# Reordering the stages of the Strassen up-projection, and the side engines' queues, in a fused decoder layer

## The chip, the cores and the metric

One core of one Trainium2 chip. The metric is the device time of one execution in microseconds (us), here the median of three runs. Each engine has a queue of its own and takes it in order; what one engine makes for another is handed over by semaphores. In rows of the profile PE is TensorE, DVE is VectorE, ACT is ScalarE, POOL is GpSimd and SP is SyncE, which issues all the DMAs.

## The reference

One layer of a decoder for 1024 prompt rows and 64 sampled rows: a parallel mLSTM and a sliding-window attention, merged and projected, and then the MLP, which is all that the change is about:

```python
x = x + merged @ w_out
xn2 = rmsnorm(x, norm_mlp)
x = x + jnp.square(jax.nn.relu(xn2 @ w_up)) @ w_down      # D = 1024, D_FF = 4096
y = rmsnorm(x, norm_final)
```

## The kernel before

**Precision.** Operands are split in two float32r parts, "hi" (rounded by ScalarE) and "lo" (the rest, made by VectorE or GpSimd by subtraction), and a product is three matmuls: hi x hi, hi x lo, lo x hi. So each operand needs a rounding, then a rest, before TensorE may use it.

**The two loops.** The MLP's two products of the prompt rows are done by Strassen-Winograd: 7 products P1 to P7 of half-size blocks in place of 8. The forms of the left side are A11, A12, A22, S1 to S4, of the right side B11, B12, B21, B22, T1 to T4 (`FORM_OF` names the pair of each product: P1 is A11 x B11, P2 is A12 x B21, P3 is S4 x B22, P5 is S1 x T1, P7 is S3 x T3 and so on). The sampled rows are computed apart by plain products.

*The up loop* runs over 16 groups g of 256 columns of `w_up`. TensorE does eight stages per group: P1 to P7, 12 matmuls of 512 columns each, and `N`, the sampled rows (16 of 256 columns); behind one of them come two small transposes (`turn_sampled`). The first group has an order of its own (`UP_FIRST`), the others have `UP_LATER`. ScalarE rounds the weights of the next group (`round_up_b` in two halves, `round_up_t` for the T forms) as soon as the stages that read the old ones are done; GpSimd makes the rests of B (`rest_up_b`, tile `ub_lo`), VectorE those of T (`rest_up_t`), and VectorE forms T (`sum_up`). VectorE also joins the products into the four blocks of the hidden layer (`join`, in the order of `JOIN_LATER`), and squares them (`squared`); GpSimd then forms S1 to S4 of the group (`sum_hidden`), and SyncE stores the seven forms (`store_hidden`, 1.79 MB). `up_dma(g + 1)` reloads `raw` when the sums and rests of the group before have been made.

*The down loop* runs over 8 blocks b, each of two groups. A full block has the stages P1, P2, P3, P5, P6, P4, P7, each of four products q of 6 matmuls, whose results go through a ring of seven banks of PSUM; the last block has half of the left side, and `last_down` follows it. The sampled rows use the eighth bank twice per block: a first sum of eight matmuls (B11 ahead of P2 and B21 behind it), and a second one (B12 and B22) behind P3. VectorE adds them up with `add_sampled(b, 0)` and `add_sampled(b, 1)`, and TensorE waits for the first add before it writes the bank again:

```python
dn_stage(b, "P3")
pe.wait_ge(n_rv, 2 * b + 1)
sampled_part(b, "B12", True, False)
sampled_part(b, "B22", False, True).then_inc(n_mm, 1)
```

P1 and P2 are copied out of PSUM by ScalarE (`copy_product`) into two buffers `cbuf` and added by GpSimd (`add_copy`), so a copy waits for the add two before it; the other products are added by VectorE (`add_stage`). In ScalarE's queue of a block the order is: rounding of A22, a copy of P1, rounding of T3, the other copies of P1, the four copies of P2, and then `round_a(b, "S3")`. In GpSimd's it is: adds of P1, the rest of B12 (tile `w_lo`), adds of P2, and then the rests of A11, A12, B11 and B21 for the next block. GpSimd's rest of B12 waits for VectorE's sum T3, and this waits for P7 of the block before.

**Ahead of the down loop** the slots of the left forms lie over what the up loop reads: A11 and A12 over the S2 form of x (free after P6), S4 and A22 over S3 (free after P7), S1 and S3 over S4 (free after P3); the loads of the accumulators `acc1` and `acc2` wait for P5. SyncE issues them in a fixed order, behind the store of group 14 and the two halves of `w_down`'s first block.

**The order on each engine is written out by hand,** and counts go with it: `rounded_forms` and `dve_forms` list the order in which ScalarE and VectorE make the forms, and every wait is for a place in these lists.

Of the kernel before, what the change touches and what calls it, by code (L numbers as in the profile page):

```python
# [5 lines left out]
F32 = mybir.dt.float32  # L6
F32R = mybir.dt.float32r
I32 = mybir.dt.int32
ALU = mybir.AluOpType
# [37 lines left out]
NG = FF // WCOLS  # L47
# [50 lines left out]
A_FORMS = ("A11", "A12", "A22", "S1", "S2", "S3", "S4")  # L98
T_FORMS = ("T2", "T1", "T3", "T4")
UP_FIRST = ("P1", "P2", "P4", "N", "P7", "P6", "P5", "P3")  # L100
UP_LATER = ("P1", "N", "P2", "P3", "P6", "P5", "P7", "P4")
UP_BANK = {x: n for n, x in enumerate(UP_FIRST)}
JOIN_FIRST = ("C11", "U2", "U3", "C21", "C22", "U4", "C12")
JOIN_LATER = ("C11", "U2", "U4", "C12", "U3", "C22", "C21")
HID_FIRST = ("11", "21", "22", "12")
HID_LATER = ("11", "12", "22", "21")
SUM_ORDER = ("S1", "S3", "S2", "S4")
DN_STAGES = ("P1", "P2", "P3", "P5", "P6", "P4", "P7")
DN_LAST = ("P1", "P2", "P3", "P5", "P6", "P7", "P4")
# [34 lines left out]

def rounded_forms():

    out = [(x, 0) for x in ("B1", "B2", "A11", "A12", "smp", "S4", "T1", "T2", "T4", "T3", "A22", "S1")]
    for b in range(NBLK):
        out += [("A22", b), ("T3", b)] if b else []
        out += [("S3", b)] + ([("S2", 0)] if b == 0 else [])  # L150
        if b + 1 < NBLK:
            out += [(x, b + 1) for x in ("A11", "smp", "A12", "S4", "B1", "B2", "T1", "S1", "T2", "S2", "T4")]
    return out


def dve_forms():

    out = [(x, 0) for x in ("B11", "A11", "A12", "+T1", "+T2", "+T4", "B21", "smp")]
    for b in range(NBLK):
        first = b == 0  # L160
        out += [(x, b) for x in ("+T3", "B22", "T4")] + ([(x, 0) for x in ("T1", "T2", "S4")] if first else [])
        out += [("T3", b), ("A22", b)] + ([("S1", 0)] if first else []) + ([("S2", 0)] if first else []) + [("S3", b)]
        if b + 1 < NBLK:
            out += [(x, b + 1) for x in ("smp", "+T1", "S4", "+T2", "T1", "S1", "+T4", "T2", "S2")]
    return out
# [113 lines left out]
def layer_kernel(nc, x_prompt, x_sample, state_C, state_n, state_m, cache_k, cache_v, norm_attn, w_in, b_gate,  # L279
# [22 lines left out]
    with ctx:  # L302
# [459 lines left out]
        def _(sp):  # L762
# [263 lines left out]
            sp.dma_start(acc1[:, :, :], x2_dram[0:HB].rearrange("i p c -> p i c")).then_inc(x2_back, 16)  # L1026
            sp.dma_start(acc2[:, :, :], x2_dram[HB:2 * HB].rearrange("i p c -> p i c")).then_inc(x2_back, 16)
            sp.dma_start(acc8[0:NS, :], x2_dram[NT - 1, 0:NS, :]).then_inc(x2_back, 16)
            load_a(0, "S1")
            load_a(0, "S3")  # L1030
            sp.wait_ge(u_mm, up_made(LAST, "P7"))
            load_a(0, "S4")
            load_a(0, "A22")
            store_hidden(LAST)
            sp.wait_ge(hid_out[0], 16 * NBLK)
            sp.wait_ge(hid_out[1], 16 * NBLK)
# [29 lines left out]
        def _(pe):  # L1066
# [548 lines left out]
            for g in range(1, NG):  # L1615
                for name in UP_LATER:
                    up_stage(g, name)
                    if name == "P3":
                        turn_sampled(g)
            for b in range(NBLK):  # L1620
                dn_stage(b, "P1")
# [15 lines left out]
        def _(act):  # L1637
# [414 lines left out]
            def keep_first(g):  # L2052

                act.wait_ge(u_mm, up_made(g, "P1"))
                if g == 0:
                    act.wait_ge(x2_out, 16 * NT)
                    act.wait_ge(norm_xn, 2 * NT)
                else:
                    act.wait_ge(u_join, joined_at(g - 1, "U2"))
                nc.scalar.activation(tmp[:, 0, :], bank[UP_BANK["P1"]][:, :], ACT.Copy).then_inc(u_p1, 1)  # L2060

            def second_rows(g):
# [63 lines left out]
            for g in range(1, NG):  # L2126
                round_up_t(g, True)
                keep_first(g)
                second_rows(g)
                if g + 1 < NG:  # L2130
                    round_up_b(g + 1, 0)
                    round_up_b(g + 1, 1)
                keep_sampled(g)
                if g + 1 < NG:
                    round_up_t(g + 1, False)
            act.wait_ge(u_mm, up_made(LAST, "P3"))
            round_b(0, 0)
            round_b(0, 1)
            round_a(0, "A11")
            round_a(0, "A12")  # L2140
            act.wait_ge(u_mm, up_made(LAST, "P4"))
            round_smp(0)
            round_a(0, "S4")
# [7 lines left out]
            for b in range(NBLK):  # L2151
                if b:
                    round_a(b, "A22")
                    copy_product(b, "P1", 0)
                    round_t(b, "T3")
                    for q in range(1, 4):
                        copy_product(b, "P1", q)
                for q in range(4):
                    copy_product(b, "P2", q)
                if b == 0:  # L2160
                    act.wait_ge(n_mm, 1)
                round_a(b, "S3")
                if b == 0:
                    round_a(0, "S2")
                if b + 1 == NBLK:
                    break
                round_a(b + 1, "A11")
                round_smp(b + 1)
                round_a(b + 1, "A12")
                round_a(b + 1, "S4")  # L2170
                round_b(b + 1, 0)
                round_b(b + 1, 1)
                round_t(b + 1, "T1")
                round_a(b + 1, "S1")
                round_t(b + 1, "T2")
                round_a(b + 1, "S2")
                round_t(b + 1, "T4")
# [8 lines left out]
        def _(dve):  # L2186
# [488 lines left out]
            def join(g, name):  # L2675

                product, other = {"C11": ("P2", None), "U2": ("P6", None), "U3": ("P7", "U2"), "C21": ("P4", "U3"),
                                  "C22": ("P5", "U3"), "U4": ("P5", "U2"), "C12": ("P3", "U4")}[name]
                dve.wait_ge(u_mm, up_made(g, product))
                if other is None:  # L2680
                    dve.wait_ge(u_p1, g + 1)
                else:
                    dve.wait_ge(u_join, joined_at(g, other))
                if name == "C11" and g >= 2:
                    dve.wait_ge(hid_out[g % 2], 16 * (g // 2))
                if name == "C21" and 0 < g < LAST:
                    dve.wait_ge(u_s, 4 * (g - 1) + 2)
                src = tmp[:, 0, :] if other is None else joint(g, other)
                nc.vector.tensor_tensor(joint(g, name), bank[UP_BANK[product]][:, :], src, ALU.add).then_inc(u_join, 1)
# [92 lines left out]
            join(0, "C12")  # L2782
            squared(0, "12")
            for g in range(1, NG):
                if g >= 2:
                    join(g - 1, "C21")
                    squared(g - 1, "21")
                    rest_up_t(g, False)
                rest_up_t(g, True)
                sampled_up(g)  # L2790
                join(g, "C11")
                squared(g, "11")
                if g + 1 < NG:
                    sum_up(g + 1, ("T1", "T3", "T2", "T4"))
                else:
                    dve.wait_ge(d_rnd, ROUNDED["B1", 0])
                    nc.vector.tensor_tensor(b1_first[:, :, :], dn_raw("B11"), dn_w("B11", False).bitcast(F32),
                                            ALU.subtract).then_inc(d_dve, 1)
                join(g, "U2")
                join(g, "U4")  # L2800
                join(g, "C12")
                squared(g, "12")
                if g + 1 == NG:
                    rest_a(0, "A11")
                join(g, "U3")
                join(g, "C22")
                squared(g, "22")
            rest_a(0, "A12")
            nc.vector.memset(acc8[NS:P, :], 0.0)
            join(LAST, "C21")  # L2810
            squared(LAST, "21")
# [6 lines left out]
            for b in range(NBLK):  # L2818
                sum_t(b, "T3")
                rest_b(b, "B22")  # L2820
                rest_t(b, "T4")
                if b == 0:
                    rest_t(0, "T1")
                    rest_t(0, "T2")
                    rest_a(0, "S4")
                rest_t(b, "T3")
                add_sampled(b, 0)
                add_stage(b, "P3")
                rest_a(b, "A22")
                if b == 0:  # L2830
                    rest_a(0, "S1")
                add_sampled(b, 1)
                if b == 0:
                    dve.wait_ge(hid_out[1], 16 * NBLK)
                    rest_a(0, "S2")
                add_stage(b, "P5")
                rest_a(b, "S3")
                if b + 1 == NBLK:
                    break
                rest_smp(b + 1)  # L2840
                add_stage(b, "P6")
                sum_t(b + 1, "T1")
                rest_a(b + 1, "S4")
                if b == 0:
                    dve.wait_ge(lowered, 1)
                add_stage(b, "P4")
                sum_t(b + 1, "T2")
                rest_t(b + 1, "T1")
                rest_a(b + 1, "S1")
                add_stage(b, "P7")  # L2850
                sum_t(b + 1, "T4")
                rest_t(b + 1, "T2")
                rest_a(b + 1, "S2")
# [324 lines left out]
```

## Time and profile before

| what | value |
|---|---|
| median of three runs | 1691.79 us (1690.52 to 1695.26) |
| profiled execution, its time | 1691.79 us |
| its span, first to last instruction | 1690.0 us |
| mean granted clock of TensorE | 0.987 |
| TensorE busy | 1625.9 us (96%) |
| VectorE busy | 1067.4 us (63%) |
| ScalarE busy | 600.7 us (36%) |
| GpSimd busy | 541.9 us (32%) |

Busy shares are over the whole span; a stage has to be looked up in its own stretch. In rows of a timeline the first number is the start, the second the duration, both in us; "x4" means four instructions merged in one row; brackets at the end of a row give the idle time of the engine ahead of it and what ended it. In rows of stretches the numbers behind the engines' busy times are the granted clock, the DMA share and GB/s. The up loop's groups 1 to 15 run to 1293.6 us of the span, the down loop's block 0 from there to 1360.4, and block 2 begins at 1403.63.

### The profile page before, as it was taken

Reading aid. Unit: us, or ns where it says so; the run is one execution under the profiler, and the core shown is the slowest. Engines: PE = TensorE matmul, PEld = TensorE weight load, DVE = VectorE, ACT = ScalarE, POOL = GpSimd, SP = SyncE. Lnnn points to the kernel's source line nnn. Section 1 sums busy time; section 2 is a strip of 40 time slices with the busy share of each in tenths; the row PEclk is TensorE's granted clock in tenths of the full one; section 3 lists DMA queues with packets and bytes.
Section 4 is the critical chain, followed back from the end, with each engine's and each line's share of the span. In section 5 each row is a group of like instructions: output and inputs, shape, how many; then the busy total and the mean of one; then the engine's idle time right before and its main releaser. Section 6 shows DMA issues by size and latency. Waiting matters only on the chain.

```text
span 1690.0 us, 23816 instructions
## 1 busy us (share of the span) xinstructions
PE 1625.9 (96%) x9377; PEld 1408.4 (83%) x9377; DVE 1067.4 (63%) x1618; ACT 600.7 (36%) x1274; POOL 541.9 (32%) x409
## 2 busy tenths in 40 slices
PE   9999999999999999999998799999998899999996
PEld 8998998999998899889887588888886677777774
DVE  5413323442155345663637988888886688888888
ACT  6423333332245333552305422222222444444422
POOL 3002001100002100210003555566661466666664
PEclk9999999999999999999999899999999899999998
DMA  6115354453312123112423143333336444444312
GB/s 216 52 35 131 61 71 92 67 71 42 56 27 50 42 51 70 26 26 46 148 50 125 56 150 137 137 137 134 124 130 253 166 130 135 137 137 138 123 40 106
DMA packets 158345, 165.93 MB, mean 98 GB/s; under 512 B 83722, under 2 KB 129810, under 8 KB 156186
## 3 DMA queue, kind: packets, MB, share of 16 engines
q1 hardware_dynamic: 158232, 164.41, 34.9%
q8 instruction: 75, 1.23, 0.3%
q14 instruction: 38, 0.30, 0.1%
HBM read 121.46 MB, written 44.63 MB: 98 GB/s over the span
## 4 chain that ended last, share of the span: by engine, by line
PE 71%; DVE 9%; issue 3%; POOL 3%; DMA 2%; ACT 2%; SPq 1%; DVEq 0%; POOLq 0%; ACTq 0%
PE bank L1123 28%; PE bank L1532 18%; PE bank L1571 7%; PE bank L1475 5%; PE bank L1068 2%; DVE a_lo_S L2709 2%; PE bank L1497 2%; DVE t_f L2733 2%; PE bank L1309 2%; POOL e L3108 2%; PE bank L1279 1%; DMA raw<-in_w_in 1%; DVE acc L2760 1%; POOL w_lo L3121 1%; DMA a_f_S<-hid_dram 1%
## 5 line engine op out<-in xcount | busy, mean ns | idle before, releaser
L1123 PE MATMUL bank<-xT_hi,w_hi 128*128 128x384 f32 (+1 forms) x1008 | 194.2, 334 | 0.7 <-ACT w_hi L1650 0.7
L1123 PE MATMUL bank<-xT_hi,w_lo 128*128 128x384 f32 (+1 forms) x1008 | 186.2, 326 | 0.0
L1123 PE MATMUL bank<-xT_lo,w_hi 128*128 128x384 f32 (+1 forms) x1008 | 186.1, 326 | 0.0
L1123 PEld LDWEIGHTS bank<-xT_hi,w_hi 128*128 128x128 f32 x1008 | 166.5, 188 | 5.2 <-issue 3.9
L2202 DVE TENSOR_TENSOR w_lo<-raw,w_hi 128x1024 fp32r<-128x1024 f32 (+1 forms) x54 | 70.4, 1304 | 157.2 <-ACT w_hi L1650 157.0
L1123 PEld LDWEIGHTS bank<-xT_lo,w_hi 128*128 128x128 f32 x1008 | 168.7, 188 | 0.0
L1123 PEld LDWEIGHTS bank<-xT_hi,w_lo 128*128 128x128 f32 x1008 | 168.7, 188 | 0.0
L3041 POOL TENSOR_SCALAR_AFFINE_SELECT pT<-pT 128x512 f32<-128x512 f32 x32 | 22.4, 700 | 308.4 <-ACT pT L1845 308.4
L1532 PE MATMUL bank<-xT_hi,w_hi 128*128 128x512 f32 x256 | 101.7, 397 | 4.1 <-issue 4.1
L1532 PE MATMUL bank<-xT_lo,w_hi 128*128 128x512 f32 x256 | 101.4, 396 | 0.0
L1729 ACT ACTIVATE sig<-bank 128x384 f32<-128x384 f32 (+1 forms) x72 | 34.0, 473 | 172.8 <-PE bank L1123 172.7
L3053 POOL TENSOR_TENSOR ub_lo<-raw,w_hi 128x1024 fp32r<-128x1024 f32 x32 | 90.2, 2840 | 12.5 <-ACT w_hi L2017 12.4
L2627 DVE TENSOR_TENSOR up_f<-raw 128x512 f32<-128x512 f32 x32 | 82.2, 2609 | 0.0
L1532 PE MATMUL bank<-sx_hi,w_hi 128*128 128x512 f32 x192 | 77.8, 405 | 3.2 <-issue 3.2
L3088 POOL TENSOR_TENSOR hst<-tmp,hst 128x512 f32<-128x512 f32 x15 | 40.1, 2675 | 125.8 <-DVE tmp L2695 125.2
L1650 ACT ACTIVATE w_hi<-raw 128x1024 fp32r<-128x1024 f32 (+1 forms) x54 | 60.3, 1116 | 52.5 <-DMA raw<-in_w_out 44.6
L2025 ACT ACTIVATE w_hi<-up_f 128x1536 fp32r<-128x1536 f32 (+1 forms) x32 | 33.9, 1061 | 125.3 <-PE bank L1532 125.3
L1571 PE MATMUL bank<-t_hi,a_hi_S 128*128 128x512 f32 x180 | 72.1, 400 | 5.4 <-DVE a_lo_S L2709 5.4
L1532 PE MATMUL bank<-sx_lo,w_hi 128*128 128x512 f32 x192 | 76.4, 398 | 0.0
L2760 DVE TENSOR_TENSOR acc<-bank,acc 128x512 f32<-128x512 f32 x96 | 62.4, 683 | 20.5 <-PE bank L1571 20.3
L1571 PE MATMUL bank<-t_hi,a_lo_S 128*128 128x512 f32 x180 | 72.7, 404 | 0.0
L1571 PE MATMUL bank<-t_lo,a_hi_S 128*128 128x512 f32 x180 | 72.0, 400 | 0.0
(369 smaller groups left out, 3930.7 us busy)
## 6 DMA issues: line engine op xcount, KB each, us to landing
hid_dram<-hst SPq DMA_DIRECT2D x15, 1792.0 KB, 5.7
raw<-in_w_in SPq DMA_DIRECT2D x64, 256.0 KB, 4.6
raw<-in_w_up SPq DMA_DIRECT2D x16, 1024.0 KB, 5.3
a_f_S<-hid_dram SPq DMA_DIRECT2D x29, 512.0 KB, 3.7
a_f_A<-hid_dram SPq DMA_DIRECT2D x24, 512.0 KB, 3.8
raw<-in_w_in SPq DMA_DIRECT2D x9, 1024.0 KB, 5.8
raw<-in_w_down SPq DMA_DIRECT2D x8, 1024.0 KB, 5.2
b_f<-in_w_down SPq DMA_DIRECT2D x8, 1024.0 KB, 7.7
```

What stands on the lines that cost most here:

```text
L1123: last = nc.tensor.matmul(out, lhsT, rhs, start=(step == 0), stop=(step == 3 * KT - 1))
L1475: last = nc.tensor.matmul(bank[m % out_ring(m)][0:rows_of(i), :], lhsT, w[:, b % 2, g * 512:(g + 1) * 512], start=(step == 0), stop=(step ...
L1532: last = nc.tensor.matmul(out[:, :], up_form(w, k, w_rest), x_form(x, k, x_rest), start=(k == 0 and n == 0), stop=(k == 3 and n == 2))
L1571: last = nc.tensor.matmul(bank[m % RING_D][:, :], (a_lo if a_low else a_hi)[a][:, sub, q * P:(q + 1) * P], dn_w(w, w_low, b)[:, sub, :], s ...
L1650: nc.scalar.activation(w_hi[:, b % 2, at], raw[:, b % 2, at], ACT.Copy)\
L1729: nc.scalar.activation(sig[:, m % 2, 0:cn], src[:, 0:cn], ACT.Tanh, scale=0.5).then_inc(free_a, 1)
L2025: nc.scalar.activation(w_hi[:, 1, a * HT:b * HT], up_f[:, a:b, :, :].rearrange("p n k c -> p (n k c)"), ACT.Copy).then_inc(u_th, 1)
L2202: ins = nc.vector.tensor_tensor(w_lo[:, b % 2, at], raw[:, b % 2, at], w_hi[:, b % 2, at].bitcast(F32), ALU.subtract)
L2627: nc.vector.tensor_tensor(v[name], x, y, ALU.subtract).then_inc(u_sum, 1)
L2760: nc.vector.tensor_tensor(v, src, v, ALU.add).then_inc(d_rv, 1)
L3053: nc.gpsimd.tensor_tensor(ub_lo[:, at], raw[:, 0, at], w_hi[:, 0, at].bitcast(F32), ALU.subtract).then_inc(u_bl, 1)
L3088: nc.gpsimd.tensor_tensor(s1, a21, a22, ALU.add).then_inc(u_s, 1)
```

## The change

The stages of the up loop's later groups get another order (P6, P5, P7 ahead of P2, P3), the joins and squares follow it, and the queues of ScalarE and VectorE are rearranged. In the up loop ScalarE rounds the second half of B after the T forms, VectorE subtracts T4's rest first, and makes the other T rests at the end. In the last group A11 and A12 are rounded and their rests made ahead of the last joins, and SyncE loads S4 and A22 ahead of S1 and S3. In the down loop VectorE makes the rests of A22, T3, (in block 0) S1 and S3 ahead of the first sampled add, and ScalarE rounds S4 of the next block behind B1 and B2. The counting lists `rounded_forms` and `dve_forms` follow. No instruction is added or removed.

```diff
-UP_LATER = ("P1", "N", "P2", "P3", "P6", "P5", "P7", "P4")
+UP_LATER = ("P1", "N", "P6", "P5", "P7", "P2", "P3", "P4")
-JOIN_LATER = ("C11", "U2", "U4", "C12", "U3", "C22", "C21")
+JOIN_LATER = ("U2", "U4", "U3", "C22", "C11", "C12", "C21")
-HID_LATER = ("11", "12", "22", "21")
+HID_LATER = ("22", "11", "12", "21")
@@ SyncE, loads ahead of the down loop
-            load_a(0, "S1")
-            load_a(0, "S3")
             sp.wait_ge(u_mm, up_made(LAST, "P7"))
             load_a(0, "S4")
             load_a(0, "A22")
+            sp.wait_ge(u_mm, up_made(LAST, "P3"))
+            load_a(0, "S1")
+            load_a(0, "S3")
             store_hidden(LAST)
@@ TensorE
-                    if name == "P3":
+                    if name == "P2":
                         turn_sampled(g)
@@ ScalarE, keep_first
-                    act.wait_ge(u_join, joined_at(g - 1, "U2"))
+                    act.wait_ge(u_join, joined_at(g - 1, "C11" if g > 1 else "U2"))
@@ ScalarE, up loop
                 if g + 1 < NG:
                     round_up_b(g + 1, 0)
-                    round_up_b(g + 1, 1)
+                    round_up_t(g + 1, False)
+                else:
+                    round_a(0, "A11")
+                    round_a(0, "A12")
                 keep_sampled(g)
                 if g + 1 < NG:
-                    round_up_t(g + 1, False)
+                    round_up_b(g + 1, 1)
             act.wait_ge(u_mm, up_made(LAST, "P3"))
             round_b(0, 0)
             round_b(0, 1)
-            round_a(0, "A11")
-            round_a(0, "A12")
@@ ScalarE, down loop
-                round_a(b + 1, "S4")
                 round_b(b + 1, 0)
                 round_b(b + 1, 1)
+                round_a(b + 1, "S4")
@@ VectorE, join
-                if name == "C11" and g >= 2:
+                if name == "U4" and g >= 2:
                     dve.wait_ge(hid_out[g % 2], 16 * (g // 2))
@@ VectorE, up loop
             for g in range(1, NG):
+                rest_up_t(g, True)
                 if g >= 2:
                     join(g - 1, "C21")
                     squared(g - 1, "21")
-                    rest_up_t(g, False)
-                rest_up_t(g, True)
                 sampled_up(g)
-                join(g, "C11")
-                squared(g, "11")
+                join(g, "U2")
                 if g + 1 < NG:
                     sum_up(g + 1, ("T1", "T3", "T2", "T4"))
-                else:
-                    (rest of B11 for the down loop, tile b1_first)
-                join(g, "U2")
                 join(g, "U4")
-                join(g, "C12")
-                squared(g, "12")
-                if g + 1 == NG:
-                    rest_a(0, "A11")
                 join(g, "U3")
                 join(g, "C22")
                 squared(g, "22")
-            rest_a(0, "A12")
+                if g + 1 < NG:
+                    rest_up_t(g + 1, False)
+                else:
+                    rest_a(0, "A11")
+                    rest_a(0, "A12")
+                join(g, "C11")
+                squared(g, "11")
+                join(g, "C12")
+                squared(g, "12")
+            (rest of B11 for the down loop, tile b1_first)
             nc.vector.memset(acc8[NS:P, :], 0.0)
@@ VectorE, down loop
+                rest_a(b, "A22")
                 rest_t(b, "T3")
+                if b == 0:
+                    rest_a(0, "S1")
+                rest_a(b, "S3")
                 add_sampled(b, 0)
                 add_stage(b, "P3")
-                rest_a(b, "A22")
-                if b == 0:
-                    rest_a(0, "S1")
                 add_sampled(b, 1)
                 if b == 0:
                     dve.wait_ge(hid_out[1], 16 * NBLK)
                     rest_a(0, "S2")
                 add_stage(b, "P5")
-                rest_a(b, "S3")
```

## Rows read from the trace of the kernel before

**Rows 1.** page, part 1 (busy us of each engine) and part 2 (granted clock in 40 slices)

```profile
PE 1625.9 (96%) x9377; PEld 1408.4 (83%) x9377; DVE 1067.4 (63%) x1618; ACT 600.7 (36%) x1274; POOL 541.9 (32%) x409
...
PEclk9999999999999999999999899999999899999998
```

**Rows 2.** stretches, one group of the up loop; us, then busy us (x instructions) per engine

```profile
1101.90:1123.72 21.82, 21.82 (x104) 17.80 (x103) 19.18 (x20) 5.39 (x7) 12.71 (x7) 1.00 0.35 133
```

**Rows 3.** stretches: block 0 of the down loop, then block 1

```profile
1293.60:1360.36 66.76, 50.93 (x184) 39.14 (x185) 51.67 (x54) 26.99 (x31) 22.91 (x9) 0.87 0.59 206
1360.36:1403.63 43.27, 42.87 (x185) 34.46 (x184) 37.81 (x38) 19.25 (x22) 28.59 (x13) 1.00 0.43 134
```

**Rows 4.** waits of TensorE from 1345 to the end: total us, times, longest

```profile
PE bank L1582 <- POOL w_lo L3121: 4.4, 7, 2.0
```

**Rows 5.** timeline, up loop: TensorE (N, P2, P3), ScalarE, GpSimd

```profile
1274.41 0.28 PE L1497 MATMUL bank<-w_hi,hs 128*128 128x256 f32 x1
...
1276.32 0.39 PE L1532 MATMUL bank<-xT_hi,w_hi 128*128 128x512 f32 x1
...
1279.12 0.40 PE L1532 MATMUL bank<-sx_hi,w_hi 128*128 128x512 f32 x1
...
1260.27 1.06 ACT L2017 ACTIVATE w_hi<-raw 128x1024 fp32r<-128x1024 f32 x1 [4.24 <-PE bank L1532]
...
1258.72 5.65 POOL L3053 TENSOR_TENSOR ub_lo<-raw,w_hi 128x1024 fp32r<-128x1024 f32 x2
```

**Rows 6.** DMA issues, with the us to landing: page, and the one at 1285.42

```profile
raw<-in_w_up SPq DMA_DIRECT2D x16, 1024.0 KB, 5.3
...
a_f_A<-hid_dram SPq DMA_DIRECT2D x1, 512.0 KB, 8.6
```

**Rows 7.** timeline of ScalarE, hand-over

```profile
1294.47 1.99 ACT L2079 ACTIVATE a_hi_A<-a_f_A 128x1024 fp32r<-128x1024 f32 x2
...
1311.49 1.06 ACT L2079 ACTIVATE a_hi_S<-a_f_S 128x1024 fp32r<-128x1024 f32 x1 [14.73 <-DMA a_f_S<-hid_dram]
```

**Rows 8.** timeline of VectorE and TensorE, hand-over and block 0

```profile
1296.16 1.22 DVE L2709 TENSOR_TENSOR a_lo_A<-a_f_A,a_hi_A 128x1024 fp32r<-128x1024 f32 x1
...
1297.43 0.79 PE L1571 MATMUL bank<-w_hi,a_hi_A 128*128 128x512 f32 x1 [3.83 <-DVE a_lo_A L2709]
...
1300.46 0.40 PE L1571 MATMUL bank<-b_first,a_hi_A 128*128 128x512 f32 x1
...
1308.35 0.42 DVE L2747 TENSOR_TENSOR smp<-smpf,smp 128x256 fp32r<-128x256 f32 x1
...
1335.06 0.79 PE L1571 MATMUL bank<-t_hi,a_hi_S 128*128 128x512 f32 x1 [5.43 <-DVE a_lo_S L2709]
...
1341.20 0.43 PE L1571 MATMUL bank<-t_hi,a_lo_S 128*128 128x512 f32 x1
```

**Rows 9.** timeline of GpSimd, block 2

```profile
1406.19 3.45 POOL L3121 TENSOR_TENSOR b_lo<-b_f,b_hi 128x1024 fp32r<-128x1024 f32 x1 [7.84 <-DVE t_f L2733]
...
1422.38 6.03 POOL L3108 TENSOR_TENSOR acc<-cbuf,acc 128x512 f32<-128x512 f32 x4
```

**Rows 10.** timeline of ScalarE, block 2

```profile
1426.49 1.05 ACT L2079 ACTIVATE a_hi_S<-a_f_S 128x1024 fp32r<-128x1024 f32 x1
```

**Rows 11.** timeline of TensorE, block 2: the second sampled product

```profile
1422.57 0.47 PE L1582 MATMUL bank<-w_hi,smp 128*128 128x512 f32 x1 [0.39 <-POOL w_lo L3121]
```

**Rows 12.** timeline of VectorE, block 2

```profile
1407.29 3.43 DVE L2709 TENSOR_TENSOR a_lo_S<-a_f_S,a_hi_S 128x1024 fp32r<-128x1024 f32 x1
...
1417.59 0.68 DVE L2768 TENSOR_TENSOR acc<-bank,acc 128x512 f32<-128x512 f32 x1
...
1422.83 1.92 DVE L2709 TENSOR_TENSOR a_lo_A<-a_f_A,a_hi_A 128x1024 fp32r<-128x1024 f32 x1
```

**Rows 13.** timeline of TensorE and ScalarE, last block

```profile
1635.20 0.77 PE L1582 MATMUL bank<-w_hi,smp 128*128 128x512 f32 x1 [1.99 <-POOL w_lo L3121]
...
1639.10 0.62 ACT L2079 ACTIVATE a_hi_S<-a_f_S 128x512 fp32r<-128x512 f32 x1
```

More of the change, by code:

```diff
@@ L145, in rounded_forms @@
 def rounded_forms():
-    out = [(x, 0) for x in ("B1", "B2", "A11", "A12", "smp", "S4", "T1", "T2", "T4", "T3", "A22", "S1")]
+    out = [(x, 0) for x in ("A11", "A12", "B1", "B2", "smp", "S4", "T1", "T2", "T4", "T3", "A22", "S1")]
     for b in range(NBLK):
@@ L151, in rounded_forms @@
         if b + 1 < NBLK:
-            out += [(x, b + 1) for x in ("A11", "smp", "A12", "S4", "B1", "B2", "T1", "S1", "T2", "S2", "T4")]
+            out += [(x, b + 1) for x in ("A11", "smp", "A12", "B1", "B2", "S4", "T1", "S1", "T2", "S2", "T4")]
     return out
 def dve_forms():
-    out = [(x, 0) for x in ("B11", "A11", "A12", "+T1", "+T2", "+T4", "B21", "smp")]
+    out = [(x, 0) for x in ("A11", "A12", "B11", "+T1", "+T2", "+T4", "B21", "smp")]
     for b in range(NBLK):
@@ L161, in dve_forms @@
         out += [(x, b) for x in ("+T3", "B22", "T4")] + ([(x, 0) for x in ("T1", "T2", "S4")] if first else [])
-        out += [("T3", b), ("A22", b)] + ([("S1", 0)] if first else []) + ([("S2", 0)] if first else []) + [("S3", b)]
+        out += [("A22", b), ("T3", b)] + ([("S1", 0)] if first else []) + [("S3", b)] + ([("S2", 0)] if first else [])
         if b + 1 < NBLK:
@@ L2787, in _ @@
                     squared(g - 1, "21")
-                    rest_up_t(g, False)
-                rest_up_t(g, True)
                 sampled_up(g)
-                join(g, "C11")
-                squared(g, "11")
+                join(g, "U2")
                 if g + 1 < NG:
                     sum_up(g + 1, ("T1", "T3", "T2", "T4"))
-                else:
-                    dve.wait_ge(d_rnd, ROUNDED["B1", 0])
-                    nc.vector.tensor_tensor(b1_first[:, :, :], dn_raw("B11"), dn_w("B11", False).bitcast(F32),
-                                            ALU.subtract).then_inc(d_dve, 1)
-                join(g, "U2")
                 join(g, "U4")
-                join(g, "C12")
-                squared(g, "12")
-                if g + 1 == NG:
-                    rest_a(0, "A11")
                 join(g, "U3")
@@ L2807, in _ @@
                 squared(g, "22")
-            rest_a(0, "A12")
+                if g + 1 < NG:
[7 more added lines that the diff above has]
+                squared(g, "12")
+            dve.wait_ge(d_rnd, ROUNDED["B1", 0])
+            nc.vector.tensor_tensor(b1_first[:, :, :], dn_raw("B11"), dn_w("B11", False).bitcast(F32),
+                                    ALU.subtract).then_inc(d_dve, 1)
             nc.vector.memset(acc8[NS:P, :], 0.0)
```

## The prediction, made before the change was run

> **What bounds the kernel now.** I read the page first: over the whole span TensorE is busy 96%, no other engine passes 63%, and TensorE's granted clock is at full speed except in three slices [rows 1]. So time is lost only where TensorE waits, or where an idle stretch has brought its clock down; the reader should look for nothing else.
>
> Next, stretches of the two loops that the change reorders. In the up loop one group takes 21.82 us, all of it TensorE's, and VectorE is busy 19.18 of them [rows 2]. In the down loop a full block takes 43.27 us, 42.87 of them TensorE's [rows 3], and the five after it are alike; seven such waits on GpSimd's `w_lo` cost 4.4 us in total there [rows 4]. Both loops are packed: an order of the side engines can't make them faster, only slower. The one loose place between them is block 0, 66.76 us instead of 43.27 [rows 3], so 23.5 us is all that a better hand-over could win.
>
> **The up loop: costed at nothing.** TensorE does the same eight stages per group (P1, N, P6, P5, P7, P2, P3, P4), so its sum stays 21.82 us, if no wait ends late. The tightest is `N` of group g+1, for the rest of the second half of B. ScalarE may now round that half only after P3, the seventh stage, which ends one stage (1276.32 to 1279.12, 2.80 us [rows 5]) before the group does: at 21.8 - 2.8 + 0.1 = 19.1 it starts and takes 1.06 us [rows 5], GpSimd needs 2.8 us (5.65 for two) [rows 5], so it is there at 23.0; `N` comes at 21.8 + 2.8 = 24.6. Slack 1.6 us. What is late next is the reload of `raw`, which waits for that rest and now goes out at 1.3 us of the next group; at 5.3 us to landing [rows 6] the weights are there at 6.7, and the first user that counts, VectorE's sums behind U2, starts when P6, the third stage, is done (P1 2.8, `N` 1.9, P6 2.8 [rows 5]) and joined (0.9), at 8.4. Slack 1.7 us. The T forms for P6 are ready some 6 us ahead, bank readers more. If the cover of `N` were gone, each microsecond missed would cost 14 us over the groups. GpSimd's four sums start about 1.3 us later (VectorE now subtracts T4 ahead of C21) but lose less to VectorE beside them; I take them as finished at the same time.
>
> **The hand-over and block 0.** A11 and A12 are asked for earlier, but in SyncE's one queue they stand behind both halves of B as before (8.6 us to landing at 1285.42 [rows 6], so 1294.0), and ScalarE rounds them from 1294.5 [rows 7]. VectorE now waits for these ahead of C11, C12 and `b1_first`: from 1295.1 two rests (2.3), two joins and squares (2.7) and `b1_first` (1.2) put P1 at about 1301.3, not 1297.43 [rows 8]. That costs nothing by itself, as the sampled product behind P1 waits for `smp`, and what VectorE does until then is the same work in another order: about 1309, as before (1308.35 + 0.42) [rows 8]. From there it gets better: S4 is loaded ahead of S1 and S3, two loads of 1.3 us each, so its rounding, and the copies queued behind it on ScalarE, move from 1311.49 [rows 7] to about 1309; and S1's rest no longer stands behind the adds of P3, for which TensorE now waits 5.43 us at 1335.06 [rows 8]. Against that stands the wait of the next part, which comes in block 0 too: S3's rest is done about 1326, so the sampled product behind P3 starts near 1327, as it does now. Net I take the 5.43 us and a little, -5.6 us; ends -9 (all moves count) and 0 (the new wait eats it).
>
> **The down loop: the term that decides.** `rest_a(b, "S3")` on VectorE moves from behind the adds of P5 to ahead of `add_sampled(b, 0)`. TensorE, after P3, waits for exactly that add (`n_rv` at 2b+1, L1629) before it may overwrite the bank with the second sampled product. And ScalarE rounds S3 only after its four copies of P2, which go two at a time by way of GpSimd's adds, themselves queued behind GpSimd's `w_lo`. No line of that chain is moved. In block 2:
> - GpSimd: the adds of P2 run from 1422.38 on, straight behind `w_lo` [rows 9];
> - ScalarE: behind its last copy of P2, S3 is rounded from 1426.49 to 1427.54 [rows 10];
> - TensorE's sampled product starts at 1422.57 today [rows 11].
>
> New: 1427.54, plus S3's rest, plus the add 0.68 [rows 12] and 0.1 of hand-over. The rest is 1.92 us where the same shape meets GpSimd's 512-element adds (1422.83), 3.43 where a 1024-element GpSimd instruction runs (1407.29) [rows 12], and 1.22 where it meets nothing (1296.16 [rows 8]). Here the adds are what runs, so 1.92: TensorE goes on at 1430.24, 7.7 us later; ends 7.0 and 9.2. Queued behind VectorE's wait are the sampled add, four adds of P3 and those of P5; they wait for nothing else and run in the pause. A22's rest, moved ahead too, adds about 0.5 us to GpSimd's adds, but saves the same later in them (it ran beside the P2 adds); zero.
>
> The row of 3.43 shows that the two engines take turns by whole instructions: GpSimd's runs 1406.19 to 1409.64 [rows 9], and VectorE's ends 1.1 us after that. The Trainium skill (SBUF — State Buffer, Who interferes with whom) says so: an instruction of VectorE with two SBUF inputs against one of GpSimd that reads SBUF waits for all of it. By that, were GpSimd's 1024-element rest of A11 first, each block would take the 9.2.
>
> On top comes the clock. TensorE would idle 8 us in each block. After the 5.43 us idle at 1335.06, fourteen matmuls took until 1341.20, 6.14 us where 14 x 0.233 = 3.26 would do: 2.9 us lost, at 1.2 GHz; after 3.83 us idle, seven took 3.03 instead of 1.63: 1.4 lost [rows 8]. The new idle is nearer the first: 2.9. The Trainium skill (TensorE: Matmul & The Clock Gate, HAM oscillation — how this bites in real kernels) has this as a cost paid again in every round of a loop with such a gap; the trace shows it only for single gaps so far. A block then costs 7.7 + 2.9 = 10.6 more, and the blocks 1 to 6 have the same rows: 63.6 us. Ends: 6 x (7.0 + 1.4) = 50.4 and 6 x (9.2 + 2.9) = 72.6.
>
> In the last block the sampled product starts at 1635.20 and S3 is rounded from 1639.10 to 1639.72 [rows 13]; its rest is half as large, 1.3 us with a turn of GpSimd's between (0.6 would be half of the free 1.22; the end above is 2.9), plus 0.8: 1641.8, so +6.6. It has a slow clock there already. From there VectorE's chain of adds sets the end, and it moves as a whole: +6.6, ends 5 and 9.
>
> **Sum.** 0 - 5.6 + 63.6 + 6.6 = +64.6 us. The profiled execution took 1691.79 us (span 1690.0), which is also the median of the three, so 1756.4 us. All low ends give 1691.8 - 9 + 50.4 + 5 = 1738, all high ones 1691.8 + 0 + 72.6 + 9 = 1773.
>
> **Rivals.**
> 1. *Faster: the new wait is covered.* It has its place at L1629 and costs nothing only if S3's rounding ended by about 1419.8, 7.7 us earlier in block 2. Then just block 0 counts, -5.6 us: 1686; at the very best all 23.5: 1668. For it speaks only that TensorE's longer block might let ScalarE and GpSimd start ahead; against it, their chain begins with VectorE's T3 sum, which waits for P7 of the block before, the stage just ahead of P1, so a longer block gives no lead.
> 2. *A milder wait.* That the chain runs ahead partly, as the backlog of VectorE's adds goes away, and the clock costs the small term: 3 to 5 us a block, 1691.8 + 6 x 4 = 1716. Only the backlog left when P7 ends could give a lead, and T3's sum can't start before P7 does end, so little can come from it.
> 3. *The up loop also breaks.* If `N` or the reload is late by 1 us beyond its slack, 14 more: 1770. It needs an error of over 1.6 us in steps of 1 to 5 us each.
> 4. *No difference.* The 63.6 is gained back at the hand-over: there are only 23.5 to gain, so it can't be unless rival 2 holds too.
>
> **Chances.** Forecast 0.76; rival 1 0.06; rival 2 0.08; rival 3 0.08; no difference 0.02. The range runs from 1730 to 1785: the forecast's own ends 1738 and 1773, with rival 3 above and a little for phase of the clock. Slower by over 0.3% (5 us, about what a measurement tells from no change) in the forecast, rivals 2 and 3: 0.92; faster 0.06; within it 0.02.
>
> **What the changed profile would show.** In the down loop a block of 53 to 54 us with TensorE busy share near 80%; a wait of the second sampled product (L1582) on VectorE's `acc` (L2768) of about 8 us, eight times, with ScalarE's S3 rounding and VectorE's `a_lo_S` just ahead; matmuls 0.43 us apart behind each. In the up loop 21.8 us as before; if not, `N` waiting for `ub_lo` (L3053). At the hand-over P1 later by some 4 us, and the 5.4 us wait for `a_lo_S` gone. What would make me wrong: copies of P2 that end sooner after TensorE, or a rest of S3 found ready when P3 ends.

## The result and the profile after

The changed kernel takes 1753.28 us (median of four runs, 1749.05 to 1755.93), the kernel before in the same comparison 1692.07 us (1690.52 to 1695.26). The ratio is 1.0357, with a 95% interval of 1.033 to 1.0384: 61 us slower. The profiled execution took 1749.21 us (span 1747.5 us) against 1691.79 us (span 1690.0 us), 57.4 us more; the accounts below are made against these two.

The head of the page after, in answer to [rows 1]:

```profile
span 1747.5 us, 23816 instructions
...
PE 1637.4 (94%) x9377; PEld 1417.9 (81%) x9377; DVE 1025.0 (59%) x1618; ACT 602.8 (34%) x1274; POOL 508.1 (29%) x409
...
PEclk9999999999999999999998999999989989989888
```

As many instructions as before, and TensorE's busy share fell. VectorE and GpSimd are busy for 42 and 34 us *less*, so they did not become the limit. The stretches below place this in the up loop, where the same instructions take 2.9 and 2.2 us less in each of 15 groups (for example the two rests of B in 2.85 + 2.54 us, 5.66 before). I read this as the two engines standing in each other's way less often; no experiment separates it. Of the last eight slices, all in the down loop, five show a clock of 8, where the kernel before has one [rows 1].

Stretches of the kernel after: a group of the up loop, then the down loop from one second sampled product to the next (blocks 1 to 2, 2 to 3, 6 to 7); they answer to [rows 2, 3]. The second sampled product of a block is the one behind P3.

```profile
1101.30:1123.12 21.82, 21.82 (x103) 17.79 (x102) 16.29 (x20) 5.50 (x7) 10.54 (x7) 1.00 0.35 133
1379.89:1431.96 52.07, 44.26 (x185) 35.55 (x185) 36.90 (x38) 19.46 (x22) 28.00 (x14) 0.93 0.36 111
1431.96:1485.20 53.24, 45.43 (x184) 36.41 (x184) 36.92 (x38) 19.45 (x22) 28.00 (x14) 0.92 0.35 109
1643.26:1692.45 49.19, 38.71 (x148) 29.71 (x149) 31.63 (x38) 14.27 (x19) 25.29 (x14) 0.85 0.22 75
```

The up loop is at 21.82 us, packed as before. A block of the down loop went from 43.27 to 52.07 and 53.24 us; the mean of the five intervals from block 1 to block 6 is 52.67. What TensorE waited for from 1280 us on, in answer to [rows 4]:

```profile
PE bank L1583 <- DVE acc L2770: 58.4, 8, 7.8
PE bank L1572 <- DVE b_first L2809: 8.6, 1, 8.6
...
PE bank L1572 <- DVE a_lo_S L2711: 1.6, 1, 1.6
```

Eight waits, one per block, 58.4 us in all, at the sampled product (L1583, one line lower than before) for VectorE's sampled add. The seven waits for GpSimd's `w_lo` no longer show: this rest still ends after P3 does, but well within the longer wait. Block 2, engine by engine. TensorE, in answer to [rows 11]:

```profile
1431.96 0.80 PE L1583 MATMUL bank<-w_hi,smp 128*128 128x512 f32 x1 [7.81 <-DVE acc L2770]
...
1436.82 0.63 PE L1572 MATMUL bank<-t_hi,a_hi_S 128*128 128x512 f32 x1
...
1437.61 0.39 PE L1572 MATMUL bank<-t_hi,a_lo_S 128*128 128x512 f32 x1
```

VectorE, in answer to [rows 12]:

```profile
1417.32 2.31 DVE L2711 TENSOR_TENSOR a_lo_A<-a_f_A,a_hi_A 128x1024 fp32r<-128x1024 f32 x1
...
1429.44 1.86 DVE L2711 TENSOR_TENSOR a_lo_S<-a_f_S,a_hi_S 128x1024 fp32r<-128x1024 f32 x1 [7.58 <-ACT a_hi_S L2080]
1431.22 0.68 DVE L2770 TENSOR_TENSOR acc<-bank,acc 128x512 f32<-128x512 f32 x1
1431.83 2.47 DVE L2762 TENSOR_TENSOR acc<-bank,acc 128x512 f32<-128x512 f32 x4
```

ScalarE, in answer to [rows 10], and GpSimd, in answer to [rows 9]:

```profile
1426.65 0.60 ACT L2119 ACTIVATE cbuf<-bank 128x512 f32<-128x512 f32 x1 [2.94 <-POOL acc L3110]
1427.87 0.60 ACT L2119 ACTIVATE cbuf<-bank 128x512 f32<-128x512 f32 x1 [0.62 <-POOL acc L3110]
1428.36 1.05 ACT L2080 ACTIVATE a_hi_S<-a_f_S 128x1024 fp32r<-128x1024 f32 x1
```

```profile
1416.60 6.42 POOL L3110 TENSOR_TENSOR e<-cbuf,e 128x512 f32<-128x512 f32 x3 [2.74 <-ACT cbuf L2119]
1422.98 2.36 POOL L3123 TENSOR_TENSOR w_lo<-raw,w_hi 128x1024 fp32r<-128x1024 f32 x1
1425.30 4.92 POOL L3110 TENSOR_TENSOR acc<-cbuf,acc 128x512 f32<-128x512 f32 x4
```

Read from GpSimd on: its `w_lo` ends at 1425.34, then its adds let ScalarE's last two copies of P2 go (1426.65, 1427.87), then S3 is rounded until 1429.41, VectorE, which has stood idle for 7.58 us, makes the rest in 1.86 us, adds the sampled sum in 0.68, and TensorE goes on. The four adds of P3 run merged (x4) behind it, as TensorE had finished P3 long before.

The hand-over and block 0 on TensorE, in answer to [rows 8], and the last block, in answer to [rows 13]:

```profile
1300.82 0.77 PE L1572 MATMUL bank<-w_hi,a_hi_A 128*128 128x512 f32 x1 [8.63 <-DVE b_first L2809]
...
1318.12 0.50 PE L1572 MATMUL bank<-b_hi,a_hi_S 128*128 128x512 f32 x1 [1.62 <-DVE a_lo_S L2711]
...
1327.63 0.50 PE L1583 MATMUL bank<-w_hi,smp 128*128 128x512 f32 x1 [3.75 <-DVE acc L2770]
...
1692.45 0.79 PE L1583 MATMUL bank<-w_hi,smp 128*128 128x512 f32 x1 [7.80 <-DVE acc L2770]
```

**Where the 57.5 us of span came from,** by the starts of the second sampled product in both traces. The up loop ends 1.4 us earlier (last matmul at 1291.81 and 1293.21); that need not be the change, since the traces below end it anywhere from 1291.3 to 1293.9 with the changed up loop and from 1291.6 to 1293.4 with the old one. In block 0 the product stands at 1327.63 and 1327.60, so the hand-over and the first part of block 0 cost 1.4. In block 1 it stands at 1379.89 and 1379.30, though that includes block 1's own longer wait: +0.6. The five intervals from block 1 to block 6 are 5 x 9.4 = 47.0 longer, the next, which ends at 1692.45 (1635.20 before), 9.6, and the tail 0.3: together 57.5.

### The profile page after: what moved, and what is told of

Its sections match the earlier page's. It is cut to its first block, busy times and chain, and to the rows that moved or that the text cites. A ratio compares the mean times of both kernels' runs of the same rounds, so it can differ in the third digit from the quotient of the medians.

```text
span 1747.5 us, 23816 instructions
## 1 busy us (share of the span) xinstructions
PE 1637.4 (94%) x9377; PEld 1417.9 (81%) x9377; DVE 1025.0 (59%) x1618; ACT 602.8 (34%) x1274; POOL 508.1 (29%) x409
## 4 chain that ended last, share of the span: by engine, by line
PE 77%; DVE 10%; POOL 5%; issue 4%; DMA 2%; ACT 2%; SPq 1%; DVEq 0%; POOLq 0%; ACTq 0%
PE bank L1124 35%; PE bank L1533 17%; PE bank L1572 7%; PE bank L1476 5%; PE bank L1069 3%; DVE a_lo_S L2711 2%; POOL e L3110 2%; DVE t_f L2735 2%; PE bank L1583 2%; PE bank L1498 2%; PE bank L1310 2%; PE bank L1280 1%; POOL acc L3110 1%; DVE acc L2762 1%; DMA a_f_S<-hid_dram 1%
## 5 line engine op out<-in xcount | busy, mean ns | idle before, releaser
L3055 POOL TENSOR_TENSOR ub_lo<-raw,w_hi 128x1024 fp32r<-128x1024 f32 x32 | 86.6, 2705 | 140.3 <-ACT w_hi L2018 140.2
L2711 DVE TENSOR_TENSOR a_lo_S<-a_f_S,a_hi_S 128x1024 fp32r<-128x1024 f32 (+1 forms) x32 | 61.7, 1930 | 52.9 <-ACT a_hi_S L2080 52.9
L3123 POOL TENSOR_TENSOR w_lo<-raw,w_hi 128x1024 fp32r<-128x1024 f32 x15 | 42.0, 2799 | 119.7 <-DVE t_f L2735 119.7
L1583 PE MATMUL bank<-w_hi,smp 128*128 128x512 f32 x32 | 17.4, 545 | 59.1 <-DVE acc L2770 58.4
```

What stands on the lines that cost most here:

```text
L1583: last = nc.tensor.matmul(bank[RING_D][:, :], smp[:, b % 2, 2 * sub + int(w[1]) - 1, :], dn_w(w, bool(low), b)[:, sub, :], start=(start an ...
L2711: nc.vector.tensor_tensor(a_lo[name][:, 0:n, :], a_f[name][:, 0:n, :], a_hi[name][:, 0:n, :].bitcast(F32), ALU.subtract).then_inc(d_dve, 1)
L3055: nc.gpsimd.tensor_tensor(ub_lo[:, at], raw[:, 0, at], w_hi[:, 0, at].bitcast(F32), ALU.subtract).then_inc(u_bl, 1)
L3123: nc.gpsimd.tensor_tensor(dn_w(name, True), dn_raw(name), dn_w(name, False).bitcast(F32), ALU.subtract).then_inc(d_pool, 1)
```

## The experiments

"Base" below is the kernel before, "changed" the kernel after. Each ratio is to base on the same chip, where its median was 1690.6 us (experiments 1 to 4), 1690.46 (5 to 8) or 1689.96 (9 and 10).

**1. Changed, with S3's rest put back.** `dve_forms` follows, here and below.

```diff
                 if b == 0:
                     rest_a(0, "S1")
-                rest_a(b, "S3")
                 add_sampled(b, 0)
...
                 add_stage(b, "P5")
+                rest_a(b, "S3")
```

> The changed kernel with one part undone: the rest of S3 stands behind the adds of P5 again. My theory (the wait of the second sampled product for an add that stands behind S3's rest is nearly all of the cost): the 7.8 us waits on VectorE's acc are gone, blocks go back to 43 to 44 us (A22's earlier rest may delay GpSimd's w_lo by 0.6 us, so 43.9), and block 0 keeps its gain: 1692 - 8 + 4, so about 1687 us, 1681 to 1692. Rival (the other moves of the down loop or the up loop's order bear a good part): over 1710 us, with the 52 us blocks partly left.

Measured: 1689.53 us, ratio 0.9992 (0.9983 to 1.0002), no difference from base: moving one line back takes all of the loss away. Its trace has no wait for the sampled add but one of 1.5 us in block 0. What the waits are now, and block 1 to 2 as a stretch:

```profile
PE bank L1583 <- POOL w_lo L3123: 11.5, 7, 3.4
PE bank L1572 <- DVE b_first L2809: 8.1, 1, 8.1
```

```profile
1371.10:1415.31 44.21, 42.86 (x184) 34.47 (x185) 37.24 (x37) 19.47 (x22) 27.49 (x14) 1.00 0.42 130
```

44.21 us, not 43.27: the wait for `w_lo` is 11.5 us where base has 4.4 [rows 4].

**2. Base, with S3's rest alone moved.**

```diff
                 rest_t(b, "T3")
+                rest_a(b, "S3")
                 add_sampled(b, 0)
...
                 add_stage(b, "P5")
-                rest_a(b, "S3")
```

> The kernel before with one part of the change alone: the rest of S3 ahead of the first sampled add. My theory: blocks of 52 to 53 us from block 1 on, 7.4 to 7.8 us more of waiting in each and 1.4 to 2.7 us of slow clock; block 0 3 to 4 us longer (S1's rest is pushed back too): 1692 + 56 + 4 + 9, about 1761 us, 1752 to 1767. Rival (it takes several moves together, as A22's rest beside it delays GpSimd and so ScalarE's copies): at most 1730 us.

Measured: 1747.24 us, ratio 1.0326 (1.0307 to 1.0344). Nearly the whole loss with the one move, yet 5 us under what I expected at the least. Two terms were too large: the wait, and block 0, which got hardly longer, not 3 to 4 us (the product of block 1 stands at 1386.18, 6.9 us later than in base, and 6.5 of this is its own longer wait). Its sampled product of block 2 and the stretch to it:

```profile
1438.49 0.80 PE L1582 MATMUL bank<-w_hi,smp 128*128 128x512 f32 x1 [6.86 <-DVE acc L2768]
```

```profile
1386.18:1438.49 52.31, 45.44 (x185) 36.40 (x185) 37.25 (x38) 19.48 (x23) 27.06 (x14) 0.92 0.36 111
```

The wait is 6.86 us, not 7.81: the other 0.95 us belongs to A22's rest, which is at its old place here (experiments 5 and 8 show this part alone). GpSimd's three adds ahead of `w_lo`, 6.42 us in the kernel after, show where it comes from:

```profile
1424.08 5.43 POOL L3108 TENSOR_TENSOR e<-cbuf,e 128x512 f32<-128x512 f32 x3 [2.74 <-ACT cbuf L2118]
```

**3. Changed, with S3's rest one place later.**

```diff
-                rest_a(b, "S3")
                 add_sampled(b, 0)
+                rest_a(b, "S3")
                 add_stage(b, "P3")
```

> The changed kernel with the rest of S3 one place later: behind the first sampled add, still ahead of the adds of P3 and P5. My theory (what costs is which reader of PSUM stands behind the rest, and how much TensorE has left to do before it needs that bank): the sampled product no longer waits, and TensorE next stands at the fourth product of P5, whose bank P3's first add must free: 25.3 + 0.7 against 25.1 us of the block, about 1 us, too short for the clock: 1692 - 8 + 7, about 1692 us, 1685 to 1699. Rival (a late rest of S3 holds up VectorE's whole queue, so the wait just moves with the adds of P3): still over 1735 us.

Measured: 1694.16 us, ratio 1.0021 (1.0012 to 1.0031). One place in the queue is worth 58 us (3.6 us over base in place of 61.2). VectorE still stands as long for S3's rounding, and the four adds of P3 behind it come as late, but TensorE has now the sampled product and three products of P5 to do in free banks:

```profile
1414.43 0.47 PE L1583 MATMUL bank<-w_hi,smp 128*128 128x512 f32 x1 [1.34 <-POOL w_lo L3123]
1421.02 0.50 PE L1572 MATMUL bank<-t_hi,a_hi_S 128*128 128x512 f32 x1 [0.32 <-DVE acc L2762]
```

At the fourth product of P5 it waits 0.32 us for P3's add, at full clock; I had put 1 us there.

**4. Changed, with ScalarE rounding S3 early.** VectorE's order is the changed one.

```diff
+                if b:
+                    round_a(b, "S3")
                 for q in range(4):
                     copy_product(b, "P2", q)
                 if b == 0:
                     act.wait_ge(n_mm, 1)
-                round_a(b, "S3")
+                    round_a(b, "S3")
```

> The changed kernel with VectorE's order untouched, and ScalarE's rounding of S3 ahead of its four copies of P2 (from block 1 on). My theory (the chain is copies of P2 by way of GpSimd's adds, then S3's rounding, then its rest): the rest can follow T3's at once, the 7.8 us waits vanish though VectorE's order is the changed one; S3's rest now meets GpSimd's w_lo and delays it by up to 1.6 us a block: about 1697 us, 1686 to 1704. Rival (VectorE's place for the rest is too early in itself): over 1735 us.

Measured: 1702.21 us, ratio 1.0062 (1.0045 to 1.0078). So VectorE's place for the rest is not too early in itself: it is too early for where ScalarE makes the rounding. It is 12.7 us slower than experiment 1. Of this 5.3 is a longer wait for `w_lo`, 16.8 us in seven, as `w_lo` itself takes 3.34 us with S3's rest beside it, not 2.37. Block 0, which the edit leaves as changed, keeps its wait of 3.8 us, with 12 matmuls at half the clock behind it:

```profile
PE bank L1583 <- POOL w_lo L3125: 16.8, 7, 2.9
PE bank L1572 <- DVE b_first L2811: 8.1, 1, 8.1
...
PE bank L1583 <- DVE acc L2772: 3.8, 1, 3.8
```

The rest is the clock in two of the later blocks. The waits of blocks 1 to 6 are alike (2.3 us), but behind those of blocks 2 and 4 seven or eight matmuls ran at half the clock and behind the others none. Two stretches from one such product to the next, blocks 1 to 2 and 2 to 3, with granted clocks of 1.00 and 0.96:

```profile
1375.92:1421.11 45.19, 42.87 (x184) 34.46 (x185) 38.33 (x39) 19.48 (x22) 28.42 (x14) 1.00 0.42 130
1421.11:1467.85 46.74, 44.42 (x184) 35.60 (x185) 37.27 (x39) 19.47 (x22) 28.35 (x14) 0.96 0.39 125
```

**5. Changed, with A22's and S3's rests back, S1's kept.**

```diff
-                rest_a(b, "A22")
                 rest_t(b, "T3")
                 if b == 0:
                     rest_a(0, "S1")
-                rest_a(b, "S3")
                 add_sampled(b, 0)
                 add_stage(b, "P3")
+                rest_a(b, "A22")
                 add_sampled(b, 1)
...
                 add_stage(b, "P5")
+                rest_a(b, "S3")
```

> The changed kernel with its up loop, hand-over and ScalarE's queue, but of VectorE's moves in the down loop only S1's rest in block 0 is kept: the rests of A22 and S3 stand behind the adds of P3 and P5 as in the kernel before. With S3's rest back alone the blocks took 44.2 us with a wait of 1.35 us for w_lo. My theory (A22's rest ahead of T3's meets GpSimd's adds and pushes w_lo back by 0.95 us a block): blocks of 43.27 us again, the wait 0.4, so 6 x 0.93 + about 1 in the last block less than with S3's rest back: about 1683 us, 1679 to 1686, faster than both kernels. Rival (the w_lo wait comes from the hand-over's other timing or ScalarE's order): no faster than with S3's rest back, 1689 us.

Measured: 1683.91 us, ratio 0.9963 (0.995 to 0.9975): faster than both kernels. The blocks are at 43.27 us again (the sampled product at 1369.10, 1412.37, 1455.63 us and so on) and the wait for `w_lo` at 0.4, so it was A22's rest that had made it longer.

**6. The same, with S1's rest back as well,** so that VectorE's down loop is base's.

> As the one before, with S1's rest in block 0 put back behind the adds of P3 too, so that VectorE's whole down loop is that of the kernel before. My theory (S1's rest ahead of the adds is the gain in block 0): TensorE waits 5 to 6 us for a_lo_S ahead of P5 of block 0 again, with up to 3 us of slow clock: 5 to 8 us more than with S1's rest moved, about 1690 us, 1687 to 1693. Rival (block 0 gains by the loads' order and ScalarE's earlier rounding): within 2 us of it, 1683 us.

Measured: 1689.69 us, ratio 0.9994 (0.9986 to 1.0003). Without S1's move there is no gain. Its block 0 waits for S1's rest at the start of P5:

```profile
1332.93 0.80 PE L1572 MATMUL bank<-t_hi,a_hi_S 128*128 128x512 f32 x1 [7.19 <-DVE a_lo_S L2711]
```

**7. As 5, with the joins of the last group ahead of the rests of A11 and A12.**

```diff
-                else:
-                    rest_a(0, "A11")
-                    rest_a(0, "A12")
                 join(g, "C11")
                 squared(g, "11")
                 join(g, "C12")
                 squared(g, "12")
+            rest_a(0, "A11")
+            rest_a(0, "A12")
```

> As the first of these, with the rests of A11 and A12 behind the last group's joins and squares of C11 and C12, so VectorE works while ScalarE waits for their loads, and the 8 us wait of P1 on b1_first shrinks to about 5. My theory (P1's late start is hidden: P3 waits for the rest of S4, whose load ends no sooner): the same as the first of these within 1.5 us. Rival (the late start is paid in full): 3 to 5 us faster than it.

Measured: 1682.51 us, ratio 0.995 (0.9938 to 0.9962). The wait of P1 is 6.6 us instead of 8.4, and the time 1.4 us less than in 5; the two intervals overlap. P1's late start is paid in small part, if at all.

**8. Base, with A22's rest alone moved.**

```diff
+                rest_a(b, "A22")
                 rest_t(b, "T3")
                 add_sampled(b, 0)
                 add_stage(b, "P3")
-                rest_a(b, "A22")
                 if b == 0:
                     rest_a(0, "S1")
                 add_sampled(b, 1)
```

> The kernel before with one part of the change alone: the rest of A22 ahead of T3's. My theory: w_lo 0.95 us later in each block, so 44.2 us blocks and 6 x 0.93 + 1.4 = 7 us more, less some 2 us in block 0, where A22's rest no longer stands ahead of S1's: about 1696 us, 1693 to 1699. Rival (the order of two rests on VectorE makes no difference, as VectorE has time to spare): 1690.6 us, within 1.

Measured: 1689.46 us, ratio 0.9997 (0.9989 to 1.0006). A miss, 3.5 us under my range. The rival's number came out (1.0 us under base), but not its reason: the order of the two rests does matter, and two effects cancel. The blocks are 44.20 us as expected, with 11.9 us of waits for `w_lo`. But block 0 gained far more than 2 us, because A22's rest (3.3 us there in base) had stood ahead of S1's, and P5 waits 0.51 us for S1's rest, not 5.43:

```profile
1326.46 0.50 PE L1571 MATMUL bank<-t_hi,a_hi_S 128*128 128x512 f32 x1 [0.51 <-DVE a_lo_S L2709]
```

**9. Base, with S1's rest alone moved.**

```diff
                 rest_t(b, "T3")
+                if b == 0:
+                    rest_a(0, "S1")
                 add_sampled(b, 0)
                 add_stage(b, "P3")
                 rest_a(b, "A22")
-                if b == 0:
-                    rest_a(0, "S1")
```

> The kernel before with one part of the change alone: in block 0 the rest of S1 stands ahead of the first sampled add and of P3's adds; up loop, hand-over, loads and all else as before. My theory (S1's rest was what P5 of block 0 waited for, behind adds that themselves wait for TensorE, and that is nearly all that the change gains there): the 5.4 us wait falls to under 3 us and its slow clock with it, 5 to 7 us less: about 1684.5 us, 1682 to 1687. Rival (the gain needs the earlier loads and the up loop's new order): 1690 us, within 1.5.

Measured: 1681.75 us, ratio 0.9949 (0.9935 to 0.9963): 8.2 us less, a little beyond the range I gave, as the whole wait went and not a half of it. In its trace S1's rest is done at 1322.03, and P5 starts at 1326.17 without a wait:

```profile
1319.72 2.31 DVE L2709 TENSOR_TENSOR a_lo_S<-a_f_S,a_hi_S 128x1024 fp32r<-128x1024 f32 x1
1326.17 0.39 PE L1571 MATMUL bank<-t_hi,a_hi_S 128*128 128x512 f32 x1
```

What `a_lo_S` still holds up is P6, which waits 0.50 us for S2's rest:

```profile
1332.43 0.50 PE L1571 MATMUL bank<-t_hi,a_hi_S 128*128 128x512 f32 x1 [0.50 <-DVE a_lo_S L2709]
```

**10. Experiment 7 once more, on one chip with 9.**

> The same kernel as joins_first once more, on the same chip as the kernel before with S1's rest alone moved, to set the two against each other. If up loop, hand-over and loads are worth nothing beyond S1's rest, the two agree within 1 us; if they are worth what the traces suggest (1.4 us at the hand-over, 2 us from the joins), this one is 2 to 3 us faster, at 1682 us.

Measured: 1680.42 us, ratio 0.994 (0.9928 to 0.9953); 1.3 us under experiment 9, with intervals that overlap, so between the two expectations and not decided. Counted from the end of its up loop, block 1's second sampled product comes 75.2 us later here and 77.5 us in experiment 9. Up loop, hand-over, load order and ScalarE's queue together, with the joins moved, are so worth 1 to 2 us, if anything. Two lines of S1's rest are nearly all of the gain, and one line of S3's rest the loss. This is the lowest median, about 9.5 us (0.6%) under base.

## Why the prediction was right, and where it was off

The forecast was 1756.4 us in 1730 to 1785; measured 1753.28. Step by step:

**What bounds the kernel.** Right: both loops packed, so the side engines could only lose there. After the change TensorE lost its time in the down loop at one wait and at the slow clock behind it.

**The up loop at nothing.** Right: 21.82 us, and no wait of TensorE from 990 us to the loop's end in either kernel (each waits once for `ub_lo` ahead of that, 1.5 us). Experiments 9 and 10, 1.3 us apart with and without its new order, do not speak against it.

**The hand-over and block 0, -5.6 us.** It came out at -5.4: block 1's product came 0.6 us later, less 7.4 of its own longer wait, plus the 1.4 by which the up loop's end was early. P1 moved to 1300.82 as worked out (1301.3), P3 began 2.0 us earlier, the wait for S1's rest was gone. But that the size fits so well is in part luck, as two terms that the prediction left out cancel. The old wait of 5.43 us took its slow clock with it, 2.9 us by the prediction's own count, less about 1.6 for the seven slow matmuls behind the new wait of 3.75 us: so the part behind the second sampled product gained 6.8 us, not 5.6. And the part up to it cost 1.4, not nothing: the product behind P1 was to come "as before" and did, at 1308.91 us of the span, but this is 17.1 us behind the last matmul of the up loop, where base has 15.6 ( experiments 7 and 10, with the joins ahead, 15.1 and 15.0). One cause was named too narrowly as well: the prediction puts P3's adds ahead of S1's rest. Experiment 8 shows that A22's rest, between those adds and S1's, was as large a part.

**The wait of the second sampled product, 7.7 us a block.** Right in mechanism and size: 7.81 - 0.39 = 7.42. Experiments 1 and 2 show that S3's place makes it, 3 that the bank behind the sampled add does, and 4 that ScalarE's queue ahead of S3's rounding does. Of its terms S3's rest took 1.86 us (1.92 taken), so it met adds, not a long instruction; the rule of the Trainium skill (SBUF — State Buffer, Who interferes with whom) would have given 9.2 us only had GpSimd's long rest been ahead, and it wasn't: ScalarE rounds A11 behind S3, and GpSimd started it at 1430.43, a microsecond after VectorE. I had set A22's effect on GpSimd's adds to zero, 0.5 us more early and as much less later. The zero was nearly right and both its parts were twice as large. In base these are the end of `w_lo` and the fourth copy of P2, which S3's rounding follows:

```profile
1420.02 2.40 POOL L3121 TENSOR_TENSOR w_lo<-raw,w_hi 128x1024 fp32r<-128x1024 f32 x1
1426.00 0.60 ACT L2118 ACTIVATE cbuf<-bank 128x512 f32<-128x512 f32 x1 [1.64 <-POOL acc L3108]
```

From the end of `w_lo` (1422.42) to the start of the rounding (1426.49) base takes 4.07 us, with A22's rest among the adds of P2. The kernel after takes 3.02 (1425.34 to 1428.36), 1.05 less, and against this its `w_lo` ends 0.95 us later after P3. Experiment 2 also takes 3.02 (1431.86 to 1434.88), though A22's rest was not moved there: it stands behind S3's in VectorE's queue, and so can't meet these adds. So the saving comes with S3's move, and A22's own move adds the full 0.95 us to the wait (6.86 without it, 7.81 with it).

**The clock, 2.9 us a block.** The mechanism was right, the term mis-sized. It took 52.67 - 43.27 - 7.42 = 2.0 us on average. Behind the waits of blocks 1 to 6 ran 6, 12, 7, 13, 8 and 13 matmuls of 0.6 us or more, so it swings between 1.4 and 2.7 us. The single gap of 5.43 us that I took the 2.9 from was the dearest of those in base; the idle of 7.8 us was longer and yet cheaper. Base itself had a longer gap that was cheaper, which the prediction did not use: behind this one, in the last block, seven matmuls ran slow, not fourteen.

```profile
1655.19 0.80 PE L1571 MATMUL bank<-t_hi,a_hi_A 128*128 128x512 f32 x1 [6.01 <-DVE acc L2760]
```

The rule of the Trainium skill (TensorE: Matmul & The Clock Gate, HAM oscillation — how this bites in real kernels) held in its form here: the cost is paid again in every block, 1.4 to 2.7 us each time. Blocks 1 to 6 so cost 6 x 7.42 + 9.9 + 2.6 = 57.0 us, not 63.6, and here lies nearly all of the 7 us between the forecast's 64.6 and the profile's 57.4.

**The last block, +6.6.** It took 9.6 + 0.3, of which 2.6 is the slow clock behind block 6's wait: 7.3.

**The rivals.** The covered wait (1686 us) and the milder one (1716) fell; VectorE idled 7.58 us ahead of the rest, and had no lead to use. The up loop's break fell too. What the faster rival put at -5.6 us without the wait came out at 1689.53 in experiment 1 and 1683.91 in 5: it would have been true of the change less S3's and A22's moves.

## What to carry to other kernels

Before an instruction is moved up in an in-order queue, look up when its input is ready on the other engine, and what now stands behind it: here the input was ready 5 us after TensorE needed the add behind it. If it must wait, let it stand behind the add that frees the next bank that TensorE will use; one place made 58 us. Changes of many moves hide a gain and a loss in one number: here two lines held 8 us of gain and one line the whole loss, and trying each move alone found both. A move can also hide a gain and a loss in itself, as A22's did in experiment 8.

## What the runs showed of the hardware that was not expected

A wait of one length did not cost one amount of clock: at 7.81 us in every block the matmuls behind it at half the clock were 6, 12, 7, 13, 8 and 13, and in experiment 4, at 2.3 us in every block, they were 0, 7, 0, 8, 0 and 0. Why the counts differ from block to block, no run here shows.

VectorE's rests and GpSimd's instructions lengthen each other: with one more rest (1.2 us where it meets nothing) ahead of GpSimd's chain, three adds took 6.42 us, not 5.43, and a block 0.95 us more, while neither engine was near its limit (37 and 27 us busy in 44, experiment 1).
